# A hybrid attention and state-space layer on eight cores: three stage borders reordered, chunk totals by two DMAs

## The chip, the cores and the metric

The kernel runs on the 8 cores of one Trainium2 chip. Each core computes one element of the batch (2048 tokens, model width 2048) with the same program; the cores exchange nothing. The metric is the device time of the slowest core in microseconds (us), the median of several executions.

## The reference, cut to what matters

```python
def hybrid_mixer(x, ...):                       # per batch element: x is (2048, 2048)
    proj = x @ w_in                             # (2048, 10280)
    q, k, v, f_logit, z_att, z_ssd, xbc, dt_raw = split(proj)
    log_f = log_sigmoid(f_logit + b_forget)
    att = fox_attention(q, k, v, log_f)         # 8 heads x 128, causal, bias F[t] - F[s], F = cumsum(log_f)
    att = att * silu(z_att)
    xbc = silu(causal_depthwise_conv(xbc, conv_w, conv_b))
    xs, Bm, Cm = split(xbc)                     # 32 heads x 64; 8 groups x 128; 8 groups x 128
    dt = softplus(dt_raw + dt_bias)             # (2048, 32)
    y = ssd_chunked(xs, dt, -exp(a_log), Bm, Cm) + d_skip * xs
    y = gated_group_rmsnorm(y, z_ssd, ssd_norm_w)
    return concat([att, y]) @ w_out             # (2048, 3072) @ (3072, 2048)

def ssd_chunked(xs, dt, A, Bm, Cm):             # chunks of 128 tokens, 16 of them; 8 groups of 4 heads
    a_cs = cumsum(dt * A) within the chunk
    y_diag = (C B^T * exp(a_cs[l] - a_cs[s]), causal) @ (xs * dt)
    states = B^T @ (exp(a_cs[-1] - a_cs) * dt * xs)
    chunk_decay = exp(a_cs[-1])                 # the chunk totals
    carry = carry * chunk_decay + states        # from chunk to chunk
    y_off = (C @ carry_before) * exp(a_cs)

x = layer_norm(2 ** 0.25 * x + hybrid_mixer(x))
```

## The kernel before

Weights and activations are bf16 in SBUF, sums are fp32 in PSUM (8 banks of 128 x 512 fp32). All instructions of an engine run in the order in which the Python code emits them; helpers (MM, TR, ACT, TT, STT, CPY) add the semaphore waits from tokens that each buffer object (b_...) keeps. TR is a transpose by TensorE. DMAs go out on two queues: SP's (`p.dma("sp", ...)`) and POOL's (`p.dma("pool", ...)`, which also turn fp32 into bf16). `inherit(news, olds)` makes a tile that reuses another's memory wait for that one's last users.

There are four stages.

1. The start. x transposed and the first weight slabs arrive. `start_q(q, qk0, vz_, lock)` projects quarter q (512 tokens): for head 0 q and k (`qk0`, two matmul groups of 16) and/or v and the gate of head pair 0 (`vz_`, four groups of 16). `start_fd` projects the forget and dt logits, `start_qk1` head 1. After `start_fd(3)` one DVE chain makes the cumulated forget gate `Gf` and its bf16 parts `Fst`; PE transposes `Gf` into `G_tok`. `load_vz(1)` fetches into `vz_slab` the 2 MB slab (in bf16) of head pair 1; `vz_slab` has one buffer, so the fetch waits for the last `start_q(3, ...)` that reads it.
2. The attention. 320 steps (head, group of 4 query blocks, key block), 80 per head pair. Step i emits the exponential E_act(i) on ACT, the scores S_mm(i+1) on PE, filling work, and PV_mm(i). Filling work in pairs 0 to 2 is the projection of the next pair (`gen_pair`: first `gen_vz`, then `gen_qk`); in pair 3 it is `gen_A(0)`, the first quarter of the scan's projections, paced by `run_A`. Scores use banks 2 and 3, PV banks 4 to 7, everything else banks 0 and 1 in turn (`nextP`). When a query group ends, O_off and O_fin scale it on DVE, and O_tr transposes it (PE), copies it (ACT, `attst`) and stores it (SP queue). In steps 1, 3, 5, ... below 60 one piece of `gen_dt` runs: it makes the tables of the scan (`dt_tok`, `nb_tok`, `ea_tok`, `dtde`, `cd_bc`), among them the chunk totals, by a second set of 16 transposes and a matmul with ones, and stores the cumulated sums in DRAM (`acs_d`), from where the scan broadcasts them.
3. The scan. 128 iterations n (8 groups of 16 chunks). Iteration n emits back_pe(n), front(n+1), back_ew(n), front_mid(n+1), the normalisation of earlier chunks (post_sq, post_rs, post_yn, post_tr), and between them a quarter of `gen_A(Q+1)`, the projections, convolution and gate of the next four chunks. `front` makes C B^T (PE, bank 0), its copy `cb_bf` and four exponentials `dec_bf` (ACT); `front_mid` makes `MT_bf` on DVE and `Xdd`, `xd` on POOL; back_pe needs MT_bf and Xdd. `carry` is multiplied by `cd_bc` on DVE. `post_tr(n)` transposes a normalised chunk into bank 4, copies it into one of two `ysm` tiles (DVE for even n, ACT for odd n) and stores it by the SP queue into `mixs`; iteration n calls it for chunk n-6.
4. The output projection and LayerNorm (`gen_out`), begun in iteration 124 as filling work. Its first use also emits `load_w(12, 16)`, four 512 KB loads of w_out, and loads of x, lng and mixed tokens, all on the SP queue. LayerNorm runs on DVE, with x in `xt`.

Between stages 2 and 3 stand the last O_tr, one `inherit` of nearly all scan tiles from all attention buffers, a memset of `cbst[1]`, then front(0) and front_mid(0).

## Time and profile before

| | |
|---|---|
| median of 3 runs | 1987.95 us |
| all runs | 1987.82, 1987.95, 2188.53 us |
| the profiled execution, time | 1988.22 us |
| its span, slowest core (core 7) | 1986.7 us |
| spans of the other cores | 1970.5 to 1985.2 us |
| PE busy in the span | 1867.1 us, 94% |
| DVE, ACT, POOL busy | 998.4, 777.5, 546.7 us |
| granted clock of core 7, mean | 0.986 |

The profile is that of one execution on core 7. Times inside it count from the first instruction of that core. PE is the matmul engine, SPq the SP engine's DMA queue. "Idle before" names what ended a wait. The run at 2188.53 us is a disturbed one; the numbers here are those of the other two and of the profiled execution.

### The profile page before, as it was taken

The page shows a single profiled execution, that of the slowest core. Times are in us where ns is not written, and L with a number is a line of the kernel's source. Part 1 is how long each engine was busy: PE and PEld are TensorE (multiplying, and loading weights), DVE is VectorE, ACT ScalarE, POOL GpSimd, SP SyncE. Part 2 cuts the span into 40 slices and gives each one's busy share as a digit, 9 for nine tenths or more (in the row PEclk, how much of TensorE's full clock was granted, in tenths as well). Part 3 has the DMA queues.
Part 4 walks back from the last instruction along what each step waited for, and adds up shares of the span by engine and source line. Part 5 has one row for each costly group of instructions (what it writes and reads, how often), then busy time and mean ns, then how long its engine had stood idle before and what let it go on. Part 6 is the DMA issues. An engine that isn't in the chain of part 4 may idle for free.

```text
span 1986.7 us, 35920 instructions; the slowest of 8 cores (1970.5 to 1986.7 us)
## 1 busy us (share of the span) xinstructions
PE 1867.1 (94%) x12310; PEld 1044.2 (53%) x12310; DVE 998.4 (50%) x2241; ACT 777.5 (39%) x1914; POOL 546.7 (28%) x730
## 2 busy tenths in 40 slices
PE   6997899999999888999999999999999997999997
PEld 2444444445444454666666666666666563444443
DVE  0033222222222334767677676767666665556555
ACT  1222433443444564555555555555545551000000
POOL 3000000000000004555555555655555550000000
PEclk9998999999999998999999999999999998999998
DMA  9909043441801501342525242432544446444431
GB/s 149 132 6 140 12 72 54 67 70 38 114 6 30 107 12 41 69 98 61 116 62 112 61 93 66 89 90 56 115 145 85 130 126 219 157 135 138 154 122 59
DMA packets 93444, 179.32 MB, mean 90 GB/s; under 512 B 25096, under 2 KB 51880, under 8 KB 86448
## 3 DMA queue, kind: packets, MB, share of 16 engines
q0 software_dynamic: 19392, 68.20, 21.5%
q1 hardware_dynamic: 73872, 108.82, 19.0%
q8 instruction: 101, 1.65, 0.3%
q14 instruction: 79, 0.65, 0.1%
HBM read 215.27 MB, written 42.22 MB: 130 GB/s over the span
## 4 chain that ended last, share of the span: by engine, by line
PE 85%; DMA 5%; ACT 4%; DVE 3%; issue 3%; SPq 0%; POOL 0%; DVEq 0%; ACTq 0%; POOLq 0%
PE bank L338 83%; DMA vz_slab<-wpack 2%; PE bank L341 2%; ACT P L350 1%; ACT tt L350 1%; DMA abc_r<-acs_d 1%; DVE MT_r L354 1%; DMA w_out_bf<-wob 1%; DVE xt L364 1%; ACT vp L369 1%; DMA mixs<-ysm_r 1%; SPq L111 0%; DMA lnb<-cpack 0%; DVE gz L364 0%; DVE atg L364 0%
## 5 line engine op out<-in xcount | busy, mean ns | idle before, releaser
L338 PE MATMUL bank<-xT_bf,slab 128*128 128x512 bf16 x2048 | 483.6, 382 | 20.1 <-DMA xT_bf<-xT 18.1
L338 PEld LDWEIGHTS bank<-xT_bf,slab 128*128 128x128 bf16 x2048 | 195.7, 98 | 234.4 <-issue 30.7
L338 PE MATMUL bank<-vz_slab,xT_bf 128*128 128x512 bf16 x1024 | 247.5, 385 | 22.9 <-DVE gz L364 13.3
L338 PE MATMUL bank<-w_out_bf,mb 128*128 128x512 bf16 x1024 | 236.4, 384 | 0.0
L338 PE MATMUL bank<-xT_bf,slab_r 128*128 128x512 bf16 x1024 | 235.7, 380 | 0.0
L350 ACT ACTIVATE dec_r<-abc_r,nb_tok 128x128 bf16<-128x128 f32 x512 | 205.0, 400 | 36.9 <-ACT dec_r L350 1.9
L350 ACT ACTIVATE tt<-bank 128x512 f32<-128x512 f32 (+1 forms) x256 | 139.1, 543 | 143.0 <-PE bank L338 135.8
L354 POOL TENSOR_TENSOR t_r<-t_r,xd_r 128x256 f32<-128x256 f32 x120 | 99.8, 831 | 342.1 <-DVE t_r L354 335.1
L338 PEld LDWEIGHTS bank<-vz_slab,xT_bf 128*128 128x128 bf16 x1024 | 98.4, 99 | 132.5 <-issue 33.8
L338 PEld LDWEIGHTS bank<-w_out_bf,mb 128*128 128x128 bf16 x1024 | 100.9, 99 | 121.8 <-issue 5.2
L354 POOL TENSOR_TENSOR abc_r<-abc_r,mask 128x512 f32<-128x512 f32 x128 | 148.9, 1163 | 22.6 <-DMA abc_r<-acs_d 22.0
L338 PEld LDWEIGHTS bank<-xT_bf,slab_r 128*128 128x128 bf16 x1024 | 97.8, 98 | 106.9 <-issue 1.4
L338 PE MATMUL bank<-vp,P 128*128 128x129 bf16 x1088 | 115.0, 220 | 28.8 <-ACT P L350 24.7
L350 ACT ACTIVATE P<-bank,G_off 128x512 bf16<-128x512 f32 x192 | 126.5, 689 | 37.7 <-PE bank L338 37.3
L338 PEld LDWEIGHTS bank<-vp,P 128*128 128x128 bf16 x1088 | 81.5, 98 | 108.7 <-issue 61.0
L338 PE MATMUL bank<-w_ex_r,mb 128*128 128x512 bf16 x512 | 121.5, 379 | 0.0
L338 PE MATMUL bank<-slab_r,xT_bf 128*128 128x256 bf16 x1024 | 119.6, 273 | 0.0
L350 ACT ACTIVATE sc_r<-sc_r 128x1 f32<-128x1 f32 x16 | 3.2, 203 | 295.5 <-DVE sc_r L359 295.5
L338 PE MATMUL bank<-slab,xT_bf 128*128 128x256 bf16 x1024 | 118.8, 273 | 0.0
L364 DVE SCALAR_TENSOR_TENSOR gz<-tt,bank 128x256 f32<-128x256 f32 x64 | 27.0, 421 | 182.1 <-ACT tt L350 178.6
L338 PE MATMUL bank<-qT,kT 128*128 128x512 bf16 (+1 forms) x320 | 111.1, 348 | 0.0
L370 DVE CAST kT<-bank 128x512 bf16<-128x512 f32 x32 | 22.1, 691 | 174.7 <-PE bank L338 174.6
(146 smaller groups left out, 2704.4 us busy)
## 6 DMA issues: line engine op xcount, KB each, us to landing
abc_r<-acs_d SPq DMA_DIRECT2D x128, 256.0 KB, 3.5
slab<-wpack POOLq DMA_DIRECT2D x20, 1024.0 KB, 10.9
xt<-x_tok SPq DMA_DIRECT2D x16, 1024.0 KB, 6.6
out<-xt SPq DMA_DIRECT2D x64, 256.0 KB, 2.5
wob<-w_out POOLq DMA_DIRECT2D x24, 512.0 KB, 25.6
slab_r<-wpack POOLq DMA_DIRECT2D x12, 1024.0 KB, 10.7
mb<-mixs SPq DMA_DIRECT2D x16, 768.0 KB, 5.3
xT_bf<-xT POOLq DMA_DIRECT2D x16, 512.0 KB, 44.8
```

What stands on the lines that cost most here:

```text
L338: return p.op("pe", lambda e: e.matmul(outap, lhsT, rhs, start=start, stop=stop), reads, writes, signal)
L341: return p.op("pe", lambda e: e.transpose(outap, in_, ident), reads, writes, signal)
L350: return e.activation(out=outap, in_=in_, func=func, scale=scale, **kw)
L354: return p.op(eng, lambda e: e.tensor_tensor(out=outap, in0=in0, in1=in1, op=op), reads, writes)
L364: return p.op(eng, lambda e: e.scalar_tensor_tensor(out=outap, in0=in0, scalar=scalar, in1=in1, op0=op0, op1=op1), reads, writes)
L369: return p.op("act", lambda e: e.copy(out=outap, in_=in_), reads, writes)
L370: return p.op(eng, lambda e: e.tensor_copy(out=outap, in_=in_), reads, writes)
```

## The change

- The start: `start_q(3)` does v and the gate first, then `load_vz(1)` is issued, then come the transposes of `Gf`, then q and k of `start_q(3)`.
- The totals: the second set of transposes into `nb_tok`, its copy, and the matmul with ones go. A DVE copy takes the last column of each chunk (`totc`, 32 x 16), a DMA stores it in DRAM (`tot_d`), a second one broadcasts it to 128 partitions into `cd_bc`, which is now laid out head first. `dtde` is made from that tile, `cd_bc` is exponentiated in place, and the scan reads `cd_bc[:, hs4, c]` with a stride.
- Attention to scan: the five tile kinds of `front` move to the memory of head slots 0 (`RA2`), which is free earlier. `run_A` is paced to end two steps sooner, and step 76 of the last pair finishes it and emits front(0) and front_mid(0). After the last step `gen_A(1)` is started and one of its projections emitted ahead of the last O_tr.
- Scan to output: copies into `ysm` from chunk 118 on are all on ACT.
- A guard in `nextP`: a bank whose accumulation is open is skipped.

```diff
 def nextP():
     pbank[0] += 1
+    if pbank[0] % 2 == openb[0]:
+        pbank[0] += 1
     return pbank[0] % 2
 # gen_vz, gen_qk, proj, z_unit: bk = openb[0] = nextP() (or nextA()); openb[0] = None ahead of the evacuation
...
-    start_q(3, True, False, False)
+    start_q(3, False, True, False)
+    load_vz(1)
     gb = nextS()                                # 16 transposes of Gf, copy to G_tok
...
-    start_q(3, False, True, False)
+    start_q(3, True, False, False)
...
-    load_vz(1)
     load_qk(2)
     start_qk1(3)
     load_qk(3)
...
         TS("dve", dt0[0:32, :], dt0[0:32, :], prm[0:32, 4:5], None, ALU.mult, None, [b_prm], [b_dt0])
         yield
-        bk = nextP()
-        for c in range(16):
-            TR(banks[bk][:, c * 32:(c + 1) * 32], dt0[0:32, c * 128:(c + 1) * 128], ident_f[0:32, 0:32], ...)
-        CPY("dve", fl(nb_tok), banks[bk][:, :], [bkb[bk]], [b_dta])
-        yield
         for c in range(16): ...                 # the scans, a yield after every four
         p.dma("sp", [8 pieces of acs_d <- dt0], "acsd", reads=[b_dt0], writes=[b_acsd])
+        CPY("dve", totc[0:32, :], dt0[0:32, :].rearrange("h (c l) -> h c l", c=16)[:, :, 127], [b_dt0], [b_tot])
+        p.dma("sp", [(tot_d[:, :], totc[0:32, :])], "totd", reads=[b_tot], writes=[b_totd])
+        p.dma("sp", [(fl(cd_bc), tot_d.rearrange("h c -> (h c)").unsqueeze(0).to_broadcast([128, 512]))], "tot",
+              reads=[b_totd], writes=[b_tot])
         yield
         ...                                     # 16 transposes, copy to ea_tok
         yield
-        bk = nextP()
-        for c in range(16):
-            MM(banks[bk][:, c * 32:(c + 1) * 32], ones_f[:, :], nb_tok[:, c, :], c == 0, c == 15, ...)
-        ACT(fl(cd_bc), banks[bk][:, :], AF.Exp, [bkb[bk]], [b_ssdc])
-        TT("dve", fl(dtde), banks[bk][:, :], fl(ea_tok), ALU.subtract, [bkb[bk], b_at], [b_ssdc])
+        TT("dve", dtde[:, :, :], cd_bc[:, :, :].rearrange("p h c -> p c h"), ea_tok[:, :, :], ALU.subtract,
+           [b_tot, b_at], [b_ssdc])
+        ACT(fl(cd_bc), fl(cd_bc), AF.Exp, [b_ssdc], [b_tot])
         yield
...
-        RA = Mem(nc, o["Fst"], o["gz0"])
+        RA = Mem(nc, o["Fst"], o["qT0"])
+        RA2 = Mem(nc, o["qT0"], o["gz0"])       # cb_bf, dec_bf, MT_bf, Xdd, xd move from RA to RA2
...
-                TT("dve", v4(carry[:, :]), v4(carry[:, :]), bc4(cd_bc[:, c, hs4]), ALU.mult, [b_ssdc], [b_carry])
+                TT("dve", v4(carry[:, :]), v4(carry[:, :]), bc4(cd_bc[:, hs4, c]), ALU.mult, [b_ssdc], [b_carry])
...
-            CPY("act" if n % 2 else "dve", ysm[i2]..., xbv[:, 0:256], [bkb[4]], [b_ysm[i2]])
+            CPY("act" if n % 2 or n >= 118 else "dve", ysm[i2]..., xbv[:, 0:256], [bkb[4]], [b_ysm[i2]])
...
         def O_tr(h, g):
-            bk = nextP()
+            bk = nextP() if in_att[0] else nextA()
...
             if hp == 3 and i_pair >= 12:
-                run_A(A_COST * (i_pair - 11) / 66)
+                run_A(A_COST * (i_pair - 11) / 64)
+            if hp == 3 and i_pair == 76:
+                inherit(b_cb + b_dec + b_MT + b_Xdd + b_xd, [b_q[0], b_k[0]])
+                run_A(1e9)
+                front(0)
+                front_mid(0)
...
+        in_att[0] = False
+        state.update(gen=gen_A(1), spent=0.0, mark=False)
+        run_A(3.5)
         for _, h2, g2 in trq:
             O_tr(h2, g2)
-        in_att[0] = False
-        inherit(all scan tiles, att_bufs)
+        inherit(the same without b_cb, b_dec, b_MT, b_Xdd, b_xd, att_bufs)
         p.dma("sp", [(normw[0][:, :], cp("normw", 0, 256))], "normw0", writes=[b_normw[0]])
         p.op("dve", lambda e: e.memset(cbst[1][:, :], 0.0), [], [b_cbst[1]])
-        front(0)
-        front_mid(0)
         for n in range(128 + LAG + 1):
-            if cq == 0 and n <= 124:
+            if cq == 0 and 0 < n <= 124:
                 run_A(1e9)
```

## Rows read from the trace of the kernel before

**Rows 1.** Windows by stage, core 7: length, busy time of each engine, granted clock, DMA.

```profile
153.50:751.00 597.50, 538.87 (x3587) 287.46 (x3585) 164.67 (x430) 255.09 (x487) 21.02 (x38) 0.99 0.37 59
...
805.00:1610.00 805.00, 794.78 (x6077) 504.48 (x6075) 561.46 (x1329) 445.25 (x1229) 456.50 (x596) 1.00 0.40 91
```

**Rows 2.** Waits of PE in 119 to 180 us, then in 1620 to 1690 us.

```profile
PE bank L338 <- DMA vz_slab<-wpack: 8.6, 1, 8.6
PE bank L341 <- DVE Gf L622: 2.1, 1, 2.1
...
PE bank L341 <- DVE ysm_r L370: 7.4, 2, 3.8
PE bank L338 <- DVE MT_r L354: 2.9, 1, 2.9
```

**Rows 3.** Chain that ended last: start, length, what; the transfers at the first and the last border.

```profile
147.16 16.09 DMA vz_slab<-wpack
...
1640.19 11.71 DMA mixs<-ysm_r
```

**Rows 4.** Timeline of PE at the start: start, length, operation and count.

```profile
119.67 6.42 PE L338 MATMUL bank<-xT_bf,slab 128*128 128x512 bf16 x29
...
129.97 16.46 PE L338 MATMUL bank<-vz_slab,xT_bf 128*128 128x512 bf16 x64
...
146.86 7.07 PE L338 MATMUL bank<-xT_bf,slab 128*128 128x512 bf16 x32
...
163.39 1.86 PE L338 MATMUL bank<-vz_slab,xT_bf 128*128 128x512 bf16 x4 [8.59 <-DMA vz_slab<-wpack]
```

**Rows 5.** Windows of 10 us behind that wait; the last three columns begin with the granted clock.

```profile
160.00:170.00 10.00, 6.61 (x32) 3.88 (x33) 0.69 (x1) 0.47 (x1) 0.00 (x0) 0.50 0.98 153
170.00:180.00 10.00, 8.66 (x55) 4.68 (x53) 4.02 (x10) 2.53 (x7) 0.00 (x0) 0.87 1.02 129
```

**Rows 6.** Timelines of PE and SP in the steps that make the scan's tables.

```profile
179.04 1.18 PE L341 MATMUL bank<-ident_f,dt 32*128 32x32 f32 x16
...
211.26 3.71 PE L338 MATMUL bank<-nb_tok,ones_f 128*128 128x32 f32 x32
...
218.79 1.02 PE L338 MATMUL bank<-vz_slab,xT_bf 128*128 128x512 bf16 x4 [1.00 <-DVE gz L364]
...
202.32 5.49 SPq L111 DMA_DIRECT2D acs_d<-dt x8
```

**Rows 7.** Tile views: landing of attst's 128 KB stores, then of acs_d's 256 KB broadcasts.

```profile
DMA to landing us min/median/max: 2.0/2.0/16.9
...
DMA to landing us min/median/max: 3.0/3.5/16.7
```

**Rows 8.** Timelines of PE, ACT and POOL between attention and scan.

```profile
749.23 0.44 PE L341 MATMUL bank<-ident_bf,atg 128*128 128x128 bf16 x4 [3.27 <-DVE atg L364]
...
755.35 0.37 PE L338 MATMUL bank<-xs_tok_r,MT_r 128*128 128x64 bf16 x4 [5.58 <-DVE MT_r L354]
...
755.83 8.97 PE L338 MATMUL bank<-xT_bf,slab 128*128 128x512 bf16 x32
...
752.74 1.87 ACT L350 ACTIVATE dec_r<-abc_r,nb_tok 128x128 bf16<-128x128 f32 x4
...
757.56 0.61 POOL L354 TENSOR_TENSOR Xdd_r<-xs_tok_r,dtde 128x256 bf16<-128x256 bf16 x1
```

**Rows 9.** Timelines of DVE and PE between scan and output.

```profile
1651.99 0.29 DVE L370 COPY ysm_r<-bank 128x256 bf16<-128x256 bf16 x1 [3.70 <-DMA mixs<-ysm_r]
...
1670.28 0.28 DVE L370 COPY ysm_r<-bank 128x256 bf16<-128x256 bf16 x1
...
1670.71 0.27 PE L341 MATMUL bank<-ident_bf,yn_r 128*128 128x128 bf16 x2 [3.82 <-DVE ysm_r L370]
1670.82 4.01 PE L338 MATMUL bank<-w_out_bf,mb 128*128 128x512 bf16 x10
```

**Rows 10.** Tile view of cd_bc: ns of one, min/median/max.

```profile
L354 DVE TENSOR_TENSOR carry_r<-carry_r,cd_bc x112: 413/420/1866, 762.8 to 1636.0; 128x256 f32<-128x256 f32 x112
```

More of the change, by code:

```diff
@@ L394, in build_program @@
     ea_tok = mem.alloc([128, 16, 32], F32, "ea_tok")
-    cd_bc = mem.alloc([128, 16, 32], F32, "cd_bc")
+    cd_bc = mem.alloc([128, 32, 16], F32, "cd_bc")
+    totc = mem.alloc([128, 16], F32, "totc")
     dtde = mem.alloc([128, 16, 32], F32, "dtde")
@@ L483, in gen_vz @@
         for t in range(16):
-            bk = nextP()
+            bk = openb[0] = nextP()
             for kc in range(16):
@@ L494, in gen_qk @@
             for g4 in range(4):
-                bk = nextP()
+                bk = openb[0] = nextP()
                 for kc in range(16):
@@ L689, in gen_dt @@
         yield
-        bk = nextP()
-        for c in range(16):
-            MM(banks[bk][:, c * 32:(c + 1) * 32], ones_f[:, :], nb_tok[:, c, :], c == 0, c == 15,
-               [b_dta, b_const], [bkb[bk]])
-        ACT(fl(cd_bc), banks[bk][:, :], AF.Exp, [bkb[bk]], [b_ssdc])
-        TT("dve", fl(dtde), banks[bk][:, :], fl(ea_tok), ALU.subtract, [bkb[bk], b_at], [b_ssdc])
+        TT("dve", dtde[:, :, :], cd_bc[:, :, :].rearrange("p h c -> p c h"), ea_tok[:, :, :], ALU.subtract,
+           [b_tot, b_at], [b_ssdc])
+        ACT(fl(cd_bc), fl(cd_bc), AF.Exp, [b_ssdc], [b_tot])
         yield
@@ L703, in gen_dt @@
         yield
-        TT("dve", fl(nb_tok), fl(nb_tok), fl(ea_tok), ALU.subtract, [b_dta, b_at], [b_ssdc])
+        TT("dve", fl(nb_tok), fl(nb_tok), fl(ea_tok), ALU.subtract, [b_dta, b_at, b_tot], [b_ssdc])
         ACT(fl(ea_tok), fl(ea_tok), AF.Exp, [b_at, b_ssdc], [b_ssdc])
@@ L736, in build_program @@
         RD2 = Mem(nc, o["gz1"], mem.top)
-        for r_ in (RA, RB, RC, RD1, RE, RD2):
+        for r_ in (RA, RA2, RB, RC, RD1, RE, RD2):
             r_.offs = offs_of
@@ L764, in build_program @@
         uf = [RD2.alloc([128, 256], F32, "uf%d" % i) for i in range(6)]
-        cb_bf = [RA.alloc([128, 128], BF16, "cb_bf%d" % i) for i in range(2)]
-        dec_bf = [RA.alloc([128, 512], BF16, "dec%d" % i) for i in range(2)]
-        MT_bf = [RA.alloc([128, 512], BF16, "MT%d" % i) for i in range(2)]
-        Xdd = [RA.alloc([128, 256], BF16, "Xdd%d" % i) for i in range(2)]
-        xd = [RA.alloc([128, 256], F32, "xd%d" % i) for i in range(2)]
+        cb_bf = [RA2.alloc([128, 128], BF16, "cb_bf%d" % i) for i in range(2)]
+        dec_bf = [RA2.alloc([128, 512], BF16, "dec%d" % i) for i in range(2)]
+        MT_bf = [RA2.alloc([128, 512], BF16, "MT%d" % i) for i in range(2)]
+        Xdd = [RA2.alloc([128, 256], BF16, "Xdd%d" % i) for i in range(2)]
+        xd = [RA2.alloc([128, 256], F32, "xd%d" % i) for i in range(2)]
         t1 = [RA.alloc([128, 256], F32, "t1%d" % i) for i in range(2)]
@@ L1027, in post_tr @@
                    [b_yn[i2], b_const], [bkb[4]], signal=(j == 1))
[L1028 removed]
+            CPY("act" if n % 2 or n >= 118 else "dve", ysm[i2][:, :, :].rearrange("p a b -> p (a b)"), xbv[:, 0:256],
                 [bkb[4]], [b_ysm[i2]])
@@ L1228, in O_tr @@
             s = g % 2
-            bk = nextP()
+            bk = nextP() if in_att[0] else nextA()
             a3 = (4 * h + g) % 3
```

18 lines of the change are left out of this document (11 added, 7 removed).

## The prediction

> **What bounds the kernel now.** I read the windows by stage first. In the scan PE is busy 794.8 of 805 us at a granted clock of 1.00, while DVE, the next, is busy 561.5; in the attention PE is busy 538.9 of 597.5 [rows 1]. So TensorE sets the pace inside the stages, and a change between them is worth the PE idle time it removes, plus what the fallen clock costs behind that idle time. Next I read the waits of PE and the chain of work that ended last, both at the borders. At the start PE waits 8.6 us for the slab of head pair 1 and 2.1 us for Gf; at scan to output it waits 7.4 us in two pieces for copies into ysm, and 2.9 us for MT [rows 2]. The chain names the transfers: the slab's takes 16.09 us from its issue at 147.16, a store of ysm 11.71 us [rows 3]. Last I read the timelines there, to see what each engine had queued.
>
> The rate at full clock is 0.2156 us per 128x512 matmul (32 span 7.07 us, less about 0.17 us by which the last one outlasts its successor's start) [rows 4].
>
> **The start.** Nothing is removed; the order changes. Before, PE begins q and k of `start_q(3)` at 119.2 (the 32 end at 126.09) [rows 4], waits 2.1 us for Gf, transposes, does the 64 v/gate matmuls, which end at about 146.4, and only then can the slab be fetched. With v and the gate first, the 64 end at 119.2 + 13.8 = 133.0; the fetch goes out 14 us earlier, and by its row's 16.1 us [rows 3] it lands at 149.1 to 149.2. When does PE want it? Before, at 163.39 less the wait of 8.6, so 154.8 [rows 2, 4]. Of that go: the Gf wait, 2.1 (Gf is made while PE multiplies); the slow matmuls behind it (64 took 16.46 where full clock takes 13.97 with the same overhang: 2.5); and slower transposes, about 0.7 if these take the 1.18 us that 16 larger ones take at full clock [rows 4, 6]. PE would want the slab at 154.8 - 5.3 = 149.5, just behind its landing. Removed: 8.6 + 5.3 = 13.9 us.
>
> Then the clock. Behind the 8.6 us of waiting the granted clock is 0.50 through 160 to 170 us and 0.87 on average to 180 [rows 5]; 0.87 means 2.6 us of that window at half speed, so half speed lasts from 163.4 to about 172.6, some 9 us nearly all busy: 4.5 us lost. Without the wait it stays near 2.4 GHz. Sum 18.4. Two things can take back some: the clock can still fall behind the tiny transposes (the 2.5 above, if it was they and not the wait), and the landing has only 0.3 us in hand. I take back 0.9 and enter 17.5, bounds 13 to 18.5. On POOL's queue `load_qk(2)` and the rest stand behind the earlier fetch as they did before; no compute of POOL is due there. DVE's queue holds the Gf chain ahead of the evacuations of the v/gate groups, which hence wait, and ACT with them for its two tanh buffers; but eight banks turn, and the first of those four is wanted again only by head 1's projection, behind the transposes and 32 matmuls, some 8 us later: this is where the chain hides, and each us beyond that would cost a us.
>
> The Trainium skill (SBUF — State Buffer, section on the two separate sides, its "DVE blocks DMA" trap) says that a DMA from POOL's queue needs POOL to write its descriptors, and that POOL is locked out while DVE runs a two-port operation, as some fp32 copies are; the earlier fetch falls into DVE's Gf chain, where the old one did not. No row of before shows such a delay. Held back by 2 us, the fetch would leave PE a wait of about 2 us and the sum of this border at 16, inside the bounds above.
>
> **The totals.** Removed from PE: 16 transposes, 1.1 us, and 32 fp32 matmuls, 3.54 us to the next start [rows 6]. The ones product also took a bank out of turn, so that the next v/gate group got the bank just left and waited 1.0 us [rows 6]; that goes. The DVE copy into nb_tok that goes was off the path. Gain 5.65.
>
> Added: a tiny DVE copy, a 2 KB store and a 256 KB broadcast on SP behind the eight stores of acs_d, which take 5.49 us to issue [rows 6]. The last scan piece now belongs to step 11 and dtde to step 17: six steps of 1.87 us (597.5 over 320 [rows 1]), 11.2 us, of which the piece itself takes some 2 (an estimate): 9.2. Needed: 5.5 for the issues, 0.4 + 2.0 for the store by attst's row, 0.1, 3.5 by acs_d's [rows 7]: 11.5. So the subtraction that makes dtde stands about 2.3 us on DVE; behind it there is a gate evacuation, due once in 2.5 steps or 4.7 us, so on average 2.3 us later, and on ACT the exponential of cd_bc, with the next step's E_act behind that. I enter a loss of 0.65. It can't be below 0; the upper bound is a landing like the 16.7 us of rows 7 in place of 3.5, 13 us, of which some 3 are covered: 10, which would turn this part into a loss of 4. I choose near the median since POOL's transfers, begun 12 to 14 us earlier, should be draining by then. Sum 5.0.
>
> **Attention to scan.** Removed: PE's 3.27 us for atg (the projection of gen_A(1), 16 matmuls or 3.45 us, lies over it), 5.58 us for MT (front(0) is done in the loop), and slow clock: 32 matmuls took 8.97 against 7.07, 1.9 us, with some 0.3 on the small ones [rows 8]. Sum 11.0. That MT was late because front's ACT work waited for the attst store, its memory being inherited from it; the new tiles do not.
>
> Added. In step 76, cb_bf and four exponentials (1.87) [rows 8] stand on ACT ahead of the last three E_acts, and PE has no filling left there. Against this the gate's last piece (8 matmuls and a tanh) left these steps. The two about cancel but for 0.9 us. Then the wait moves: DVE's memset of cbst[1] still waits for the attst store (2.0 [rows 7]) and the ACT copy ahead of it, and back_ew(0), MT(1), and on POOL uf(0) and Xdd(1) stand behind. From the transposes, 0.9 later than the old 749.23, that is some 0.6 + 2.0, then 0.5 for the memset and two operations like the 0.42 of rows 10, then on POOL uf(0) and Xdd(1) at about 0.61 each [rows 8]: 755.3. PE has the transposes, back_pe(0), front(1) and 16 matmuls, some 4.1 us, until 754.2, and waits 1.1 to 1.5. Net 11.0 - 0.9 - 1.5 = 8.6; bounds 5 (all the ACT time is seen, and the clock falls) to 10.
>
> **Scan to output.** The first ysm wait (3.6 us, ended by the copy at 1651.99) stays: that copy waits for the store of 1640.19, which stands behind `load_w(12, 16)` on SP, and PE's next transpose needs bank 4 whichever engine copies; likewise the 2.9 for MT, behind a late x tile [rows 2, 3, 9]. The second goes: chunk 122's copy stood on DVE until 1670.28 behind the LayerNorm of the first tile, and PE waited 3.82 us; ACT is idle there. Behind it ten matmuls took 4.01 us against 2.16, so 1.85 more [rows 9]. Gain 5.7. Late next is the transpose of chunk 124, which needs post_rs on DVE behind the same LayerNorm; DVE, no longer held at 1648 to 1652, gets there some 3 us sooner, so I see no new wait; were there one, it would take up to 3. Bounds 2.5 to 6.
>
> **Free edits.** The guard in nextP, the memory move and `cd_bc` as a strided operand: the multiply reads four scalars per 64 columns in either layout, 0.42 us each in the row, 112 times [rows 10]. The guard could only shift banks by one.
>
> **Sum.** 17.5 + 5.0 + 8.6 + 5.7 = 36.8 us from the profiled execution's own time of 1988.2 (span 1986.7 and 1.5 around it): 1951.4. It lies 0.3 above the median of the runs shown, so I say 1951. Behind the borders PE sets the pace, so what is saved there reaches the end.
>
> **Rivals.**
> - *The start closes only in part.* The slab lands late, or the clock falls behind the transposes. For it: 0.3 us in hand, and half speed did follow the transposes before. Against: no wait precedes them now. Price 2 to 5 us, one for each us late: 1954 to 1956.
> - *The totals' chain becomes the wait.* DVE and ACT stand for the broadcast, and E_act(18) with them. For it: landings of 16.7 and 16.9 us exist under load [rows 7]. Against: medians of 2.0 and 3.5. Price up to 10 us: 1956 to 1961.
> - *Slower than before.* The strided cd_bc makes the carry multiply slow. DVE has (805 - 561)/128 = 1.9 us free per chunk [rows 1]. Below 2.3 us per multiply nothing shows; to eat 36.8 us over 112 it must take over 2.65 us, six times the median and above the 1.87 that the slowest took [rows 10]. At 3 us: (3 - 2.3) x 112 = 78 more, 2030. Against: element count and type are the same.
> - *The borders give nothing* (PE was covered anyway). The waits are PE's own and on the chain, so this I leave out.
>
> **How the numbers follow.** The forecast, all four parts near their entries: 0.70, own range 1945 to 1957. Start in part: 0.14. Totals' chain: 0.14. Strided multiply: 0.02. The low ends of the four parts (13 - 4 + 5 + 2.5, a gain of 16) hardly come together; the range that leaves out 2 in 10 is 1943 to 1962. Faster by over 2% (about what a measurement of this kernel can tell from no change) means below 1948.2, 3 us under the forecast: 0.22, all from the forecast's own lower side (the high ends, 18.5 + 5.65 + 10 + 6, sum to 40). Slower by over 2%: 0.02, the multiply. The rest, 0.76, is within 2%.
>
> **What would show it.** Right: POOL's fetch of the slab near 133 us and no PE wait above 1 us before the first v/gate matmul of pair 1, at about 150, with a clock of 1.00 behind it; no ones product; back_pe(0) within 5 us of the last PV; one ysm wait of about 3.6 us at the end, not two. Wrong: DVE or ACT waiting on a DMA into cd_bc by more than 2 us; carry multiplies above 0.5 us; a PE wait for Xdd or MT(1) above 3 us at the scan's second chunk; a half-speed window at 130 to 140 or 750 to 760 us.

## The result

The changed kernel takes 1969.33 us (median of 4 runs, 1968.05 to 1969.95); against the kernel before the ratio is 0.9906, 95% interval 0.9882 to 0.9930. That is 18 to 19 us less, and not the 36.8 forecast: the time lies outside the range of 1943 to 1962. Times of experiments below are medians of their undisturbed executions (two of e10 and of e13, three of e2, e4, e5 and e12, nine of e14, four of the others). The profiled execution's slowest core is now core 4, with a span of 1967.8 us against 1986.7 of core 7 before.

Where the gain stands and where it went is read by landmarks of TensorE, which come in the same order in all these kernels: the last group of 16 forget-and-step matmuls (its start ends "head"), the 4th, 12th, 96th and 124th of the 128 causal-mask matmuls (16 per head, counted from 0: the 96th opens the last head pair, the 124th belongs to its step 76), the first matmul of back_pe for scan steps 4, 104, 108 and 124, and the transposes of chunks 122 and 124. The stretches are differences of the starts of these rows in the timelines of PE, in us:

```
                 head  start totals    mid   pair border    scan  w-load     to  end 1  end 2   rest
                 -fd3  -m4    -m12    -m96  -m124  -b4    -b104   -b108  -b124  -t122  -t124  -last PE
before, core 7  115.6  68.84  65.62 409.34  82.22  43.30  693.19  34.47 110.62  35.68  21.43  291.98
after,  core 4  117.5  51.62  65.74 409.30  87.52  36.73  695.04  33.46 110.78  37.92  15.76  291.98
before, mean    116.6  65.75  65.62 409.34  82.68  43.54  693.32  31.52 110.64  33.70  19.68  291.98
after,  mean    116.9  51.04  63.48 409.34  88.33  36.57  695.05  31.87 110.80  34.98  15.76  291.99
```

"Mean" is over the eight cores of the profiled execution; the two means sum to 1964.3 and 1946.1, so 18.2 us of gain. By parts: the start +14.7, the totals +2.1, the last pair -5.65 and the border behind it +7.0, the scan up to step 104 -1.7, the two stretches at the end -1.3 and +3.9, all others together -0.9. From the slowest core before to the slowest after the same parts are +17.2, -0.1, -5.3, +6.6, -1.85, -2.2 and +5.7.

**The start**, first the chain that ended last (start, length, what), which answers to [rows 3]; then the timeline of PE, which answers to [rows 4], and the windows, which answer to [rows 5]:

```profile
135.68 17.41 DMA vz_slab<-wpack
...
1625.79 12.52 DMA mixs<-ysm_r
```

```profile
120.98 13.98 PE L341 MATMUL bank<-vz_slab,xT_bf 128*128 128x512 bf16 x64
134.89 1.15 PE L344 MATMUL bank<-ident_f,Gf 8*128 8x8 f32 x16
135.97 7.08 PE L341 MATMUL bank<-xT_bf,slab 128*128 128x512 bf16 x32
...
153.23 1.02 PE L341 MATMUL bank<-vz_slab,xT_bf 128*128 128x512 bf16 x4 [1.82 <-DMA vz_slab<-wpack]
```

```profile
160.00:170.00 10.00, 9.09 (x55) 4.50 (x55) 7.57 (x18) 3.66 (x8) 0.00 (x0) 1.00 1.00 127
170.00:180.00 10.00, 8.90 (x57) 4.47 (x56) 5.73 (x16) 4.01 (x10) 0.00 (x0) 1.00 1.06 118
```

The reader is to see the 64 v/gate matmuls at 13.98 us where they took 16.46, no wait for Gf, the fetch out at 135.68, a wait for it of 1.82 where 8.59 stood (half of the cores have none, two have 2.1), above the 1 us that the prediction allowed, and 1.00 where the clock was 0.50 and 0.87.

**The totals**, by the timeline of SP's queue, then of all engines, then windows (length, busy PE, PEld, DVE, ACT, POOL, granted clock, DMA share, GB/s); these answer to [rows 6], on core 4:

```profile
179.37 8.25 SPq L111 DMA_DIRECT2D acs_d<-dt  x8
187.71 0.32 SPq L111 DMA_DIRECT2D tot_d<-totc  x1
191.15 0.34 SPq L111 DMA_DIRECT2D cd_bc<-tot_d  x1
```

```profile
194.62 1.01 DVE L357 TENSOR_TENSOR dtde<-cd_bc,ea_tok 128x512 f32<-128x512 f32 x1 [5.90 <-DMA cd_bc<-tot_d]
195.79 0.63 ACT L353 ACTIVATE cd_bc<-cd_bc 128x512 f32<-128x512 f32 x1 [5.44 <-DVE dtde L357]
...
198.15 0.59 PE L341 MATMUL bank<-vp,P 128*128 128x129 bf16 x4 [3.39 <-ACT P L353]
...
199.50 3.62 PE L341 MATMUL bank<-vz_slab,xT_bf 128*128 128x512 bf16 x8
```

```profile
190.00:198.00 8.00, 4.76 (x28) 2.22 (x26) 1.48 (x3) 2.19 (x6) 0.00 (x0) 0.95 0.18 54
198.00:205.00 7.00, 6.85 (x27) 3.26 (x28) 1.72 (x5) 2.81 (x7) 0.00 (x0) 0.57 0.00 0
```

DVE stands 5.90 us for the broadcast, ACT 5.44 for DVE with the attention's exponential queued behind, PE 3.39 for P; then PE runs 7 us at 0.57, 3.0 us lost: eight matmuls take 3.62 us where they take 1.89 at full clock. What was saved on PE came back as this. Core 4 is the worst case: its stretch is 65.74, the others have 59.98 to 64.77.

**The last pair**, which no step of the prediction priced, by the waits of PE between the 96th and the 124th mask (engine, line, releaser: sum, times, longest), before on core 7, then after on core 4, and by the window of the same stretch, before and after:

```profile
PE bank L338 <- ACT P L350: 13.6, 19, 1.3
PE bank L341 <- DVE atg L364: 1.5, 3, 0.6
PE bank L338 <- DVE rv L1221: 0.8, 1, 0.8
```

```profile
PE bank L341 <- ACT P L353: 14.1, 18, 1.2
PE bank L341 <- DVE acc L357: 1.8, 2, 1.5
PE bank L344 <- DVE atg L367: 1.5, 3, 0.7
PE bank L341 <- DVE xs_tok_r L367: 1.3, 1, 1.3
```

```profile
659.37:741.59 82.22, 65.75 (x592) 41.90 (x591) 31.88 (x86) 52.58 (x92) 4.41 (x6) 1.00 0.37 71
644.19:731.71 87.52, 68.79 (x601) 43.59 (x599) 32.57 (x87) 53.27 (x93) 6.67 (x9) 0.96 0.35 67
```

The stretch is longer by more than these waits. On the mean core PE is idle 3.4 us longer in it and busy 2.3 us longer: 8 matmuls of the gate, which stood behind the 124th mask before, are inside now, and the granted clock is lower, 0.96 where it was 0.98.

**Attention to scan**, the timeline of PE and one row of that of DVE; these answer to [rows 8]:

```profile
735.35 0.33 PE L341 MATMUL bank<-vp,P 128*128 128x129 bf16 x3 [1.83 <-ACT P L353]
...
736.51 5.30 PE L341 MATMUL bank<-xT_bf,slab 128*128 128x512 bf16 x16
741.65 0.39 PE L344 MATMUL bank<-ident_bf,atg 128*128 128x128 bf16 x4
...
746.81 0.28 PE L341 MATMUL bank<-xs_tok_r,MT_r 128*128 128x64 bf16 x4 [1.04 <-DVE MT_r L357]
748.28 0.27 PE L341 MATMUL bank<-Xdd_r,B_tok_r 128*128 128x256 bf16 x1 [1.19 <-POOL Xdd_r L357]
```

```profile
745.25 0.48 DVE L1317 MEMSET cbst_r<- 128x512 bf16 x1 [2.56 <-DMA mixs<-attst]
```

The waits of 3.27 for atg and 5.58 for MT (its first product) are gone; 1.83 for P, 1.04 for MT and 1.19 for Xdd stand in their place, and the first projection behind P's waits took 5.30 us where the next 16 matmuls took 3.62.

**Scan to output**, timelines of PE and ACT; these answer to [rows 9]:

```profile
1634.87 0.37 PE L341 MATMUL bank<-xs_tok_r,MT_r 128*128 128x64 bf16 x4 [3.71 <-DVE MT_r L357]
...
1638.90 0.37 PE L344 MATMUL bank<-ident_bf,yn_r 128*128 128x128 bf16 x2 [3.45 <-ACT ysm_r L372]
1639.07 6.30 PE L341 MATMUL bank<-w_out_bf,mb 128*128 128x512 bf16 x16
```

```profile
1638.39 0.37 ACT L372 COPY ysm_r<-bank 128x256 bf16<-128x256 bf16 x1 [11.15 <-DMA mixs<-ysm_r]
```

One wait for ysm, not two; the wait for MT is 3.71 where it was 2.9. **The carry multiply**, by the tile view of cd_bc, has not changed [rows 10]:

```profile
L357 DVE TENSOR_TENSOR carry_r<-carry_r,cd_bc x112: 410/420/1923, 746.8 to 1620.3; 128x256 f32<-128x256 f32 x112
```

### The profile page after: what moved, and what is told of

Same layout as the page of the kernel before. It is cut to its first block, busy times and chain, and to the rows that moved or that the text cites. A ratio compares the mean times of both kernels' runs of the same rounds, so it can differ in the third digit from the quotient of the medians.

```text
span 1967.8 us, 35826 instructions; the slowest of 8 cores (1952.0 to 1967.8 us)
## 1 busy us (share of the span) xinstructions
PE 1857.9 (94%) x12262; PEld 1037.5 (53%) x12262; DVE 997.1 (51%) x2236; ACT 778.4 (40%) x1919; POOL 547.0 (28%) x730
## 4 chain that ended last, share of the span: by engine, by line
PE 83%; DMA 5%; ACT 4%; DVE 4%; issue 3%; SPq 1%; POOL 1%; DVEq 0%; ACTq 0%; POOLq 0%
PE bank L341 82%; DMA vz_slab<-wpack 2%; PE bank L344 1%; ACT P L353 1%; ACT tt L353 1%; SPq L111 1%; DVE MT_r L357 1%; DMA abc_r<-acs_d 1%; DMA w_out_bf<-wob 1%; DMA mixs<-ysm_r 1%; ACT vp L372 1%; DVE xt L367 0%; ACT attst L372 0%; DVE acc L357 0%; DVE gz L367 0%
## 5 line engine op out<-in xcount | busy, mean ns | idle before, releaser
L341 PEld LDWEIGHTS bank<-vz_slab,xT_bf 128*128 128x128 bf16 x1024 | 97.8, 98 | 120.8 <-issue 19.7
L341 PE MATMUL bank<-vp,P 128*128 128x129 bf16 x1088 | 116.0, 221 | 35.3 <-ACT P L353 29.4
L353 ACT ACTIVATE P<-bank,G_off 128x512 bf16<-128x512 f32 x192 | 126.2, 688 | 40.2 <-PE bank L341 40.1
```

The lines of the kernel that those rows point to most:

```text
L341: return p.op("pe", lambda e: e.matmul(outap, lhsT, rhs, start=start, stop=stop), reads, writes, signal)
L353: return e.activation(out=outap, in_=in_, func=func, scale=scale, **kw)
```

## The experiments

The theory from these rows: the forecast failed in four places, a paced count put down as free (the last pair), a broadcast that came late (totals), a scan that runs 1.7 us longer, and waits that moved at the end. Its rivals, for each: the new bank choice or the strided totals did it, or the start's gain is taken back by whatever follows. Means of stretches are over eight cores, as above.

**e1: the pacing.** One number put back.

```diff
-run_A(A_COST * (i_pair - 11) / 64)
+run_A(A_COST * (i_pair - 11) / 66)
```

> The changed kernel with one number put back: the first scan pieces of the last head pair are paced over 66 steps again instead of 64. Each of the eight heads has 16 causal-mask matmuls on TensorE; the stretch from the 96th to the 124th is the last pair up to the insertion at its step 76, and took 82.3 to 83.6 us before, 87.5 to 89.9 after. Theory A (the finer pacing puts the pieces at other steps, and VectorE and ScalarE are late for P and acc there): the stretch returns to 82 to 84 us on every core, the time falls by about 5, to about 1964. Rival B (the new bank choice, which skips the bank of an open group, makes the pieces wait for one another): the stretch stays at 87 to 90 us and the time at 1968 to 1970.

1966.06 us (ratio to before 0.9883, 0.9861 to 0.9906). The pair's stretch is 82.84, against 88.33 after and 82.68 before: Theory A, and Rival B falls. But the border grows from 36.57 to 39.20, so pair and border together gain 2.9, not 5, and the time 3.3. The waits of PE in that pair are then:

```profile
PE bank L341 <- ACT P L353: 13.7, 18, 1.2
PE bank L344 <- DVE atg L367: 0.9, 2, 0.6
PE bank L341 <- DVE rv L1228: 0.8, 1, 0.8
```

The waits for acc and xs_tok are gone. Two rows of after show them, at pieces that had moved by some steps:

```profile
689.66 0.27 PE L341 MATMUL bank<-vp,P 128*128 128x129 bf16 x2 [1.54 <-DVE acc L357]
...
705.43 0.40 PE L341 MATMUL bank<-vp,P 128*128 128x129 bf16 x4 [1.25 <-DVE xs_tok_r L367]
```

**e2: the totals undone** (transposes, ones matmuls and the old layout are back).

```diff
-dtde = cd_bc (broadcast by DMA) - ea_tok; cd_bc = exp(cd_bc)
+bank = ones @ nb_tok; cd_bc = exp(bank); dtde = bank - ea_tok
-bc4(cd_bc[:, hs4, c])
+bc4(cd_bc[:, c, hs4])
```

> The changed kernel with the chunk totals put back to before's form (16 transposes, 16 ones matmuls, the multiply of the carry reads unit-stride again). Theory A (the two DMAs and the wait for them eat what the removed 32 TensorE instructions give): the stretch from the 4th to the 12th causal mask, 63.4 to 65.7 us after on seven cores, is 65.6 on all, as before; the time is 1968 to 1972. Rival B (the totals did gain their 5 us somewhere else): the time rises by 4 to 5 us, to about 1974. For the scan: if the strided reading of the totals costs the 1.85 us that the scan has lost, its stretch from the 4th piece of the scan to the 104th falls from 695.0 to 693.2; if not, it stays at 695.0.

1970.92 us (0.9906, 0.9884 to 0.9929). Totals' stretch 66.24, scan 695.33. So in the changed kernel the totals were worth about 2.8 of 5 in their stretch; the 1.6 us of time lie within the spread of the two kernels' executions (1968.9 to 1972.5, and 1968.1 to 1970.0). The strided layout has no part in the scan's loss: that rival falls.

**e3: the first reader of the totals two steps later.**

```diff
+for _ in range(2):
+    yield
 TT("dve", dtde, cd_bc, ea_tok, ALU.subtract, ...)
```

> The changed kernel with the first reader of the broadcast totals (the VectorE subtraction) two attention steps later in the list of side work, everything behind it two later as well. Theory A (VectorE stood 5.9 us at the broadcast with the attention's own work queued behind it, so the removed TensorE work came back as a wait): the stretch from the 4th to the 12th causal mask falls from 63.4 to 65.7 to about 60 us on every core (core 0 had 59.97 where the DMA came in time), the time by 4 to 5, to about 1965. Rival B (the stretch is set by the side work's ScalarE and VectorE time, not by that wait): it stays at 63 to 66 us and the time at 1968 to 1970.

1968.91 us (0.9896, 0.9877 to 0.9916); the stretch is 63.31, so neither theory's numbers as they stood. From the 7th to the 8th mask it took 20.9 and 19.2 us (cores 0 and 7) against 23.3 and 22.8 in after (cores 4 and 2), but from the 11th to the 12th 31.1 and 29.4 against 27.4 and 27.6: the operations behind the subtraction still stood close together, on core 7 DVE waited 2.4 us for ACT's ea_tok, the next gz was late and PE waited 2.5 for it. The wait was moved, not removed. PE's longest wait for P was 0.7 on every core, and on the three cores whose granted clock stayed at 1.00 the stretch was 61.6.

**e9: the same chain, spread out.** One operation of DVE or ACT in a step, the first two steps later.

```diff
+inherit([b_q[2], b_k[2]], [b_dt0])      # stood at the end of the chain
+yield; yield
 dtde = cd_bc - ea_tok
+yield
 cd_bc = exp(cd_bc)
 yield
 dtde = exp(dtde); dt_tok = 0.5 * dt_tok
+yield
 dtde = dtde * dt_tok
 ...                              # and so on to ea_tok
```

> The changed kernel with one thing more: the VectorE and ScalarE operations behind the totals stand further apart, one operation of each engine in an attention step, the first of them two steps later. Theory A (the totals' 5 us were eaten by VectorE and ScalarE standing at one another and at the broadcast): the stretch from the 4th to the 12th causal mask falls from 63.4 to 65.7 to 58 to 60 us on every core, the time by 4 to 5, to about 1964. Rival B (it fell to 58 to 60 in the run with everything together because of the bank choice): it stays at 63 to 66.

1965.70 us (0.9888, 0.9873 to 0.9904): 3.6 less than after. The stretch falls to 60.59 (59.97 to 61.65 over the cores), which is 5.0 below before, as much as the prediction entered. The timeline of DVE shows no wait at the subtraction, and the windows a full clock:

```profile
196.76 1.01 DVE L357 TENSOR_TENSOR dtde<-cd_bc,ea_tok 128x512 f32<-128x512 f32 x1
```

```profile
190.00:198.00 8.00, 7.75 (x53) 4.24 (x53) 3.10 (x7) 3.43 (x7) 0.00 (x0) 1.00 0.05 12
198.00:205.00 7.00, 6.59 (x39) 3.20 (x38) 3.53 (x10) 3.96 (x10) 0.00 (x0) 1.00 0.00 0
```

**e4: the scan's bank turn put back.**

```diff
 for _, h2, g2 in trq:
     O_tr(h2, g2)
+    abank[0] -= 1
```

> The changed kernel with the scan's bank counter set back by one for each of the last head's output transposes, which since the change take their bank from that counter. Theory A (the 1.85 us that the scan has lost come from its groups standing on the other of two banks than before): the stretch from the 4th to the 104th scan step falls from 695.0 to 693.2 us, the time by about 2. Rival B (strided totals, or the first scan tile's other start): it stays at 695.0.

1970.47 us (0.9902, 0.9880 to 0.9925), scan 695.15. Theory A falls.

**e5: the border from attention to scan undone** (no work at step 76, no projection ahead of the last transposes, pacing over 66).

```diff
-if hp == 3 and i_pair == 76: inherit(...); run_A(1e9); front(0); front_mid(0)
...
-state.update(gen=gen_A(1), ...); run_A(3.5)        # ahead of the last O_tr
+front(0); front_mid(0)                             # behind it, as before
```

> The changed kernel with the border from attention to scan put back to before's form: no first scan tile finished at step 76, no second tile begun ahead of the last transposes, the pacing over 66 steps; the start, the totals and the end stay as changed. Theory A (moving the tile's end inside the last pair takes work out of the border but adds nearly as much to the pair): the pair and border together (from the 96th causal mask to the 4th scan step) take 125 to 126 us as before, against 124.2 after and 121.8 with the move and the old pacing; the scan from its 4th to its 104th step returns to 693.2 us, because it lost its 1.85 us through the other phase of the tiles; the time is 1968 to 1970. Rival B (the scan's loss has another cause): the scan stays at 695.0 and the time is 1970 to 1972.

1970.16 us (0.9905, 0.9883 to 0.9928). Pair and border together are 126.2, as before (126.2), against 124.9 after: the whole edit of this border is worth 1.3 us in place, and at most some 1 us of time (1970.2 against 1969.3). The scan is 694.34, which is 0.7 of the 1.7 us back; so the border explains at most part of the scan's loss.

**e6: the ysm edit undone.**

```diff
-CPY("act" if n % 2 or n >= 118 else "dve", ysm[i2], ...)
+CPY("act" if n % 2 else "dve", ysm[i2], ...)
```

> The changed kernel with the last copies of the scan's results on VectorE and ScalarE in turn again. Theory A (the copy that waited on VectorE's queue was worth the whole of what the end gained): the stretch between the transposes of scan steps 122 and 124, 15.76 us on every core after, returns to 17.6 to 21.4, the time rises by 2 to 5 us, to 1971 to 1974. Rival B (the store before it is late either way and only hands the wait on): the stretch before it gets shorter by the same and the time stays at 1969.

1976.21 us (0.9936, 0.9916 to 0.9955): 6.9 more, above the 2 to 5 that were expected. The stretch to chunk 124 is 17.4 to 23.3, on the slowest core 23.32. Its waits of PE at this border:

```profile
PE bank L344 <- DVE ysm_r L373: 8.4, 2, 4.9
PE bank L341 <- DVE MT_r L357: 2.9, 1, 2.9
```

Both waits for ysm are back, so this edit did what was forecast of it.

**e7: another bank choice.** While a group of filling work is open, others take the other bank and the turn is not advanced.

```diff
-pbank[0] += 1
-if pbank[0] % 2 == openb[0]:
-    pbank[0] += 1
+if openb[0] is not None:
+    return 1 - openb[0]
+pbank[0] += 1
 return pbank[0] % 2
```

> The changed kernel with one line of its bank choice changed: while a group of filling work stands open in one of the two side banks, every other request takes the other one and the turn isn't advanced, so that the next group of filling work takes the bank that has rested. Theory A (TensorE waited for the VectorE evacuation of gz because two groups in a row took one bank, 11 times, 10.3 us in all): these waits go and the time falls by 5 to 10 us, to 1959 to 1964. Rival B (the waits move on to P and vp, since VectorE and ScalarE set the pace of the pair): it stays at 1967 to 1970.

1965.38 us (0.9882, 0.9862 to 0.9901), 4 less. The waits for gz, of after and then of e7 (whole span, core 4):

```profile
PE bank L341 <- DVE gz L367: 10.3, 11, 1.3
```

```profile
PE bank L341 <- DVE gz L367: 4.3, 4, 1.1
```

From the 12th to the 96th mask 4.2 us go on every core; the totals' stretch gets 2.9 longer (66.33), the start's 1.7 shorter. The time is 1.4 above what Theory A allowed: its mechanism is right, with part of the wait moved on, as B had it. Why the totals' stretch grows was not tried.

**e10: the late weight loads one by one.** One of the eight 512 KB loads of w_out every eight scan steps from step 34, not all at step 102.

```diff
-if n // 16 == 6: load_w(16, 24)
+if 34 <= n < 98 and n % 8 == 2: load_w(16 + (n - 34) // 8, 17 + (n - 34) // 8)
```

> The changed kernel with the eight late weight loads issued one every eight scan steps from step 34 on instead of all at step 102. Theory A (the burst delays the decay rows, POOL waits for them and TensorE for POOL, on one core of each pair): the stretch from scan step 104 to 108 is 28.6 to 29.1 us on every core, against 29.1 to 33.5; the time falls by about 4, to 1965. Rival B (the wait comes back where the single loads stand): the stretch up to step 104 grows by as much.

1962.98 us, some 6 less than after. The stretch from step 104 to 108 is 27.84 on all cores, against 29.1 to 33.5; the scan is 695.07 as in after, so nothing comes back ahead of it. In after, the waits there are (core 4, POOL's, then PE's):

```profile
POOL abc_r L357 <- DMA abc_r<-acs_d: 8.1, 1, 8.1
```

```profile
PE bank L341 <- POOL Xdd_r L357: 3.4, 1, 3.4
```

In e10 neither is there. The burst is older than the change: the same stretch took 29.0 to 34.5 before.

**e11: the start undone, and e13: the start alone** on the kernel before.

```diff
-start_q(3, False, True, False); load_vz(1); ...; start_q(3, True, False, False)
+start_q(3, True, False, False); ...; start_q(3, False, True, False); ...; load_vz(1)
```

> The changed kernel with the border at the start put back (the two last start blocks in the old order, the fetch of the next head pair's weights behind them). Theory A (the start's reordering is worth the 17 us that its stretch showed, and nothing behind it takes them back): the stretch from the last forget-and-step matmul to the 4th causal mask, 49.7 to 55.1 us after, returns to 62 to 69, the time rises by 13 to 17, to 1982 to 1986. Rival B (the later stretches were longer because the start was shorter): the time rises by less than 10.

1979.79 us (0.9957, 0.9941 to 0.9973): 10.5 more. The start's stretch is 65.37 (before 65.75), but the totals' is 61.71, not 63.48, and the scan 694.54. The 10.5 lie between the two theories' numbers: some of what the start gives, the totals lose (1.8 us on the mean core).

> The kernel before with the border at the start alone reordered (v and gate of the first pair ahead of q and k, the fetch of the next pair's weights right behind). Taking this border back out of the changed kernel cost 10.5 us of time. Theory A (the border is worth what its stretch shows and the missing rest is taken back in the totals' steps behind it only because the totals' DMAs then meet the fetched weights): here, with the totals by matmul, the stretch from the last forget-and-step matmul to the 4th causal mask falls from 65.7 (mean of the cores) to about 51, the one behind it stays at 65.6, the time falls by 14 to 17, to 1972 to 1975. Rival B (about a third of the start's gain is lost in the next steps whatever the totals do): the stretch behind it grows to 67 to 70, and the time falls by 9 to 12.

1975.55 us (1974.35 and 1976.74), 12 to 15 less than the 1988.93 of the kernel before beside it (median of ten). Start 51.56, totals 66.03, scan 693.45. Theory A by the stretches, with the time just above its range: alone, the start keeps its 14.2, and what follows does not change.

**e14: the totals alone** on the kernel before.

```diff
-bank = ones @ nb_tok; cd_bc = exp(bank); dtde = bank - ea_tok
+dtde = cd_bc (broadcast by DMA) - ea_tok; cd_bc = exp(cd_bc)
```

> The kernel before with the totals alone changed to two DMAs. Theory A (with the old start no weights arrive at that moment, so the broadcast is in time): the stretch from the 4th to the 12th causal mask falls from 65.6 to 61 to 62 us, as it was with the start put back, the time by about 4, to 1984. Rival B (VectorE stands for the broadcast in any case): the stretch falls by 2 or less, the time by at most 2. The scan from its 4th to its 104th step stays near 693.3 if the strided totals don't matter to it.

1986.34 us (0.9984, 0.9974 to 0.9994), 2.6 less; the totals' stretch is 61.70, 3.9 less, on every core 61.5 to 62.1; the scan 693.94. Theory A by its numbers, but not for its reason: POOL's loads do run at that moment, and DVE does stand for the broadcast. So the two parts give 14.2 and 3.9 alone, and 14.7 and 2.1 together. SP's queue, then DVE, on core 5, and the waits of PE for P in that stretch:

```profile
195.64 5.79 SPq L111 DMA_DIRECT2D acs_d<-dt  x8
...
209.12 1.02 DVE L357 TENSOR_TENSOR dtde<-cd_bc,ea_tok 128x512 f32<-128x512 f32 x1 [4.11 <-DMA cd_bc<-tot_d]
```

```profile
PE bank L341 <- ACT P L353: 2.4, 7, 0.7
```

DVE stands 4.11 us here, and no wait of PE for P is above 0.7. The same holds on all 18 cores of after, e1, e11 and e14 where DVE stands 4.7 us or less; on the other 14, where it stands 5.4 or more, PE's longest wait for P is 1.7 to 4.3. So what counts is how late the broadcast comes, and that hangs on SP's queue, where the eight stores of acs_d are issued ahead of the two new DMAs. They meet POOL's last loads there: not the slab, which landed at 153.09 (core 4 of after), but five loads of w_out queued behind it. By runs, over the cores, in us:

```
                     stores begin before  issue of   8th issue ends,  DVE stands for  PE's longest
                     the last load lands  the eight  from landing     the broadcast   wait for P
before                  -4.7 to -2.0      5.2 to 5.8
start alone (e13)        0.1 to  1.5      5.1 to 5.8
totals alone (e14)       5.0 to  7.9      4.8 to 6.4  -1.5 to  0.0     1.8 to 4.6     0.7
start undone (e11)       5.2 to  7.6      4.5 to 6.4  -1.2 to  0.0     2.1 to 4.7     0.7
after                    5.4 to  9.3      4.8 to 8.7  -1.0 to -0.4     2.5 to 6.4     0.7 to 3.4
```

With the two DMAs the eighth issue ends within 1.5 us of the landing of POOL's last load, on every core, so the issue is as long as what is left of the loads. The start's edit lets the loads end some 10 us earlier and the stores begin 14 earlier; the totals' edit, which takes a piece out of the side work, lets the stores begin 8 earlier. Together the stores begin 22 earlier (23 from core 7 before to core 4 after), 8.4 us ahead of the loads' end on the mean core instead of 6.3. How busy POOL's queue is does not tell the cases apart: in those microseconds it has 62 to 88% of the DMA engines' time in e14, 80 to 90% in after. That the loads hold up the stores is inferred from these times; no run moved the loads.

**e8: together**: the pacing of e1, the banks of e7, the chain of e9, the loads of e10, and four buffers for ysm instead of two.

```diff
+the lines of e1, e7, e9 and e10
-ysm = [... for i in range(2)]           # used as ysm[i2]
+ysm = [... for i in range(4)]           # used as ysm[n % 4]
```

> The changed kernel with what the other runs point to, together: pacing over 66 steps; the bank choice of the run before; the chain behind the totals spread over more attention steps, one operation of VectorE or ScalarE at a time; the eight late weight loads one at a time through the scan's middle instead of all at scan step 102; four buffers instead of two for the scan's results. If each is worth what its stretch showed: pair and border about 2.5, banks 5 to 10, the wait behind the totals 4 to 5, the weight loads 4.5 on the slower cores (the stretch from scan step 104 to 108 at 29 to 30 on all), the first wait for a result buffer 2 to 3: 1969 less 17 to 24, 1945 to 1952. If the gains only move the waits on: 1960 to 1966.

1947.27 us (0.9795, 0.9773 to 0.9817), 22 below after and inside what was expected. Totals' stretch 59.00, mid 405.15, pair and border 122.8, step 104 to 108 28.62, first stretch at the end 30.20. The four buffers were tried only here; without them that last stretch was 34.0 to 35.3 (e1, e7, e9, e10).

**e12: the same with the totals by matmul.**

```diff
-tot_d, cd_bc by two DMAs
+16 transposes, nb_tok, 16 ones matmuls (as e2; 32 rows in the trace); the rest as e8
```

> The run with everything together, but the totals by transposes and ones matmuls as before. Theory A (the totals' edit is worth its 5 us once nothing waits for the broadcast): the stretch from the 4th to the 12th causal mask, 58.2 to 59.9 us there, rises to 63 to 65, the time from 1947 to 1952. Rival B (spreading the chain gave all of it, and the 32 TensorE instructions lay beside other work): the stretch stays at 58 to 61 and the time at 1947.

1945.98 us (0.9789, 0.9771 to 0.9806): no slower than e8. The stretch is 62.39, 3.4 longer as A has it, but the sum of all stretches is 1926.7 against 1925.9: the border is 1.5 shorter, the loads' stretch 0.8, the pair 0.6. Why these give it back is not settled. The totals' edit thus shows its gain in place and hardly in the time.

**e15: front at step 79 instead of 76**, on e8.

```diff
 if hp == 3 and i_pair == 76:
     inherit(...)
     run_A(1e9)
+if hp == 3 and i_pair == 79:
     front(0)
     front_mid(0)
```

> The run with everything together, with the first scan step's front (one TensorE product, five ScalarE operations, the work behind them) at step 79 of the last pair instead of 76, behind the last exponentials of the attention. Theory A (at step 76 its 1.9 us of exponentials on ScalarE hold up the last P, and TensorE waits for P): the last pair and the border together, 122.8 us there, fall by 2 to 4, the time to about 1944. Rival B (the wait only moves to the first scan step's MT): they stay within 1 us of 122.8 and the time at 1947.

1942.14 us (0.9764, 0.9748 to 0.9779): the fastest version, 47 us below before and 27 below after. Pair and border fall from 122.8 to 120.1: Theory A, though the last transposes now wait 2.2 for their bank. The time falls by 5.1; what goes beyond the 2.7 lies in other stretches and is not explained by this edit. ACT makes dec behind the last P, and MT of scan step 0 is still in time; timelines of ACT and PE, core 5:

```profile
720.02 0.74 ACT L353 ACTIVATE P<-bank,G_tok 128x256 bf16<-128x256 f32 x2 [0.43 <-PE bank L341]
...
721.25 1.88 ACT L353 ACTIVATE dec_r<-abc_r,nb_tok 128x128 bf16<-128x128 f32 x4
```

```profile
726.80 0.38 PE L344 MATMUL bank<-ident_bf,atg 128*128 128x128 bf16 x4 [2.23 <-DVE uT_r L373]
727.02 0.28 PE L341 MATMUL bank<-xs_tok_r,MT_r 128*128 128x64 bf16 x4
```

## Why the prediction was wrong, step by step

**The start: right, 17.5 foreseen, 17.2 from slowest core to slowest, 14.7 on the mean core.** Fetch 11.5 us earlier (13.4 counted from the end of the head), slow matmuls and fallen clock gone, wait 1.8 instead of nothing. The 17.5 was read from core 7, whose stretch of 68.84 was among the longest (62.3 to 69.0 over the cores), so it was the gain of a slow core; alone on the old kernel the edit gave 12 to 15 us of time (e13). The Trainium skill (SBUF — State Buffer, section on the two separate sides) says that POOL cannot write a transfer's descriptors while DVE runs a two-port operation. The row shows a fetch of 17.41 us in place of 16.09, and its first packet left 2.8 us after the issue where it had been 2.4; so the trace bounds such an effect here at 1.3 us and does not show that it was this.

**The totals: the mechanism named as a rival came in; the term mis-sized was the issue of the stores.** Entered at 5.0, measured at 2.1 (mean) and -0.1 (core 4). The chain was worked out as 5.5 + 0.4 + 2.0 + 0.1 + 3.5; it took 8.3 for the issues, 3.4 and 3.3 for the two landings. The sentence that failed is "POOL's transfers ... should be draining by then": it moved the fetch by 14 us and left out that the steps behind it move by 23, so that the stores begin 9 us ahead of the last load's end where they had begun 3 behind it. And of the wait that came, 5.9 us on DVE, the price was put at 0.65, with the exponential and P behind it named but not priced; on PE it was 3.4 of waiting and 3.0 of slow clock. A wait as short as the 2.3 that the prediction worked out costs PE nothing (2.47 on core 0 of after, whose stretch is 59.98). That the stretch comes to the entered 5.0 with the chain spread (e9) is luck: with the matmuls put back beside the spread chain it is still 3.2 below before (e12, with the banks of e7), so most of that gain is the spreading's.

**Attention to scan: 8.6 foreseen, 1.3 measured, the largest miss.** The border itself gave 7.0. The rest was lost ahead of it, 5.65 us in the last pair, where the prediction priced nothing: the step from 66 to 64 in `run_A` was treated as part of the move. It shifts each piece of filling work, pieces met acc and xs_tok before DVE had them (e1), and 8 matmuls of the gate came from the border into the pair. The faster pace emptied the border by 2.6 us and lengthened the pair by 5.5 (e1). And the ACT work of step 76, put at 0.9, gave back 2.7 once it stood at step 79 (e15, beside the other edits of e8). Of the bounds "5 to 10" the lower one wasn't low enough, since it counted ACT's own time and the clock, and nothing ahead of step 76.

**Scan to output: the step was right, a neighbour was not.** The second wait went (stretch 15.76 on all cores, e6 6.9 us of time); ahead of it 1.3 us on the mean and 2.2 on the slowest core were lost. There the wait for MT is 3.7 instead of 2.9, and the last four loads of w_out made PE wait 0.9; why they came later was not tried. One term of this part was read too high: the 1.85 for slow matmuls sets 4.01, a length with its overhang, against 2.16 without; ten such matmuls in a row of after take 2.32, so it was 1.7.

**The free edits.** The strided totals cost nothing in the multiply (0.42 us as before) and in the scan (e2); the rival with 2030 us falls. The subtraction that reads them strided took 1.01 us where the old one, which read them from a bank, took 0.69, once. The scan's 1.7 us stay open: neither the layout (e2, 695.3) nor the banks (e4, 695.15) carry them; with the start alone it is 693.45, with the totals alone 693.94, without the border 694.34, with the chain spread 694.12. No run shows through what they come. That the scan begins earlier is not it: the start alone moves it by 13 us, and the scan takes 0.13 more.

**The miss as a sum**, on the mean core: start 2.8, totals 2.9, attention to scan 7.3, scan to output 3.1, scan 1.7, the rest 0.9; together 18.6 of 36.8.

## What to carry to other kernels

Whoever moves one border earlier moves everything behind it: compare the new time of each transfer with that of the step that meets it, not with its old surroundings (alone 14 and 4 us, together 17). A paced count is no free edit where TensorE already waits for other engines (16 of the 83 us of the last pair); read the stretch that it paces, not only the border that it empties. And an operation that waits for a DMA is priced by the work queued behind it, and may be free up to a point (4.7 us of DVE here): a step per operation between two engines gave back 3.6 us without touching any work.

## What the hardware showed that was not expected

Issuing the same eight stores on SP took 5.5 us where POOL's loads were over (core 7 before), and 8.3 where they had 9.2 us to go (core 4 after): the issue ended about when the loads did, 0.4 to 1.0 us ahead on the cores of after. A 128 KB store issued ahead of them landed 19.2 us after its issue, where the median of its kind is 2.0. On every core of before, after, e9, e11, e13 and e14 such a store, issued 12.8 to 19.7 us before POOL's last load landed, landed 0.15 to 0.27 us behind it.

Waits of PE were followed by slow matmuls that cost nearly as much again: 3.4 us, then 7 us at a granted clock of 0.57, most of them at 1.2 GHz, the lower of its two levels (3.0 lost); 1.83 and 0.47 at step 76, then 16 matmuls in 5.30 us instead of 3.62; 3.71 and 3.45 at the end, then 16 in 6.30. A fall does not need such a wait: on core 5 of e14 the clock is 0.76 in 205 to 212 us, with no wait for P above 0.7.

In the burst of eight loads (4 MB) five of the eight cores of after took 33.1 to 33.5 us from step 104 to 108, the other three 29.1 to 29.7; with single loads all took 27.84.
